# The gate's norm moved out of its input: token factors into the sigmoid's scale, weights into the gate's matrix

**Profiler page.** One profiled execution on the slowest core, in us unless ns is written; L12 is line 12 of the kernel. 1 busy time (PEld: TensorE's weight loads), 2 busy tenths in 40 slices (PEclk: granted clock), 3 DMA queues, 4 the chain that ended last, 5 costly groups with the idle time before them and its releaser, 6 DMA issues.

```text
span 757.6 us, 8676 instructions
## 1 busy us (share of the span) xinstructions
PE 738.5 (97%) x3396; PEld 607.7 (80%) x3396; DVE 470.8 (62%) x504; ACT 378.4 (50%) x508; POOL 117.8 (16%) x92
## 2 busy tenths in 40 slices
PE   7999999999999999999999999999999999998996
PEld 7888877878877888888888888888888888886785
DVE  5547885576668576546454951586356744498754
ACT  5534456644665733304565523562357326553565
POOL 1021310766455000000002000110002000100000
PEclk9999999999999999999999999999999999999999
DMA  9632223342242253101967693477627681883211
GB/s 333 182 103 85 83 84 113 125 153 85 92 159 61 80 211 122 57 29 34 382 195 166 159 278 119 113 160 252 198 56 161 198 252 55 178 235 112 88 56 55
DMA packets 48256, 107.14 MB, mean 141 GB/s; under 512 B 4692, under 2 KB 6360, under 8 KB 48216
## 3 DMA queue, kind: packets, MB, share of 16 engines
q1 hardware_dynamic: 41352, 85.59, 33.9%
q0 software_dynamic: 5632, 16.78, 12.1%
q10 hardware_dynamic: 1232, 4.23, 1.7%
HBM read 89.77 MB, written 4.23 MB: 124 GB/s over the span
## 4 chain that ended last, share of the span: by engine, by line
PE 87%; DVE 8%; issue 2%; ACT 2%; DMA 1%; SPq 0%; DVEq 0%; ACTq 0%
PE acc L1471 25%; PE acc L1473 25%; PE acc L1472 25%; PE side L1533 3%; PE side L1630 2%; PE side L1473 1%; PE side L1471 1%; PE side L1472 1%; DVE w_lo L986 1%; DVE ring_lo L1277 1%; DVE h L1349 1%; PE side L1597 1%; DVE conv L1185 1%; DVE h L1334 1%; DMA gain<-in_norm_mix_g 1%
## 5 line engine op out<-in xcount | busy, mean ns | idle before, releaser
L986 DVE TENSOR_TENSOR w_lo<-w_raw,w_hi 128x1024 fp32r<-128x1024 f32 (+1 forms) x64 | 88.5, 1390 | 32.0 <-ACT w_hi L596 31.4
L1471 PE MATMUL acc<-w_hi,a_hi 128*128 128x512 f32 x256 | 104.4, 408 | 0.0
L1473 PE MATMUL acc<-w_hi,a_lo 128*128 128x512 f32 x256 | 100.0, 391 | 0.0
L1472 PE MATMUL acc<-w_lo,a_hi 128*128 128x512 f32 x256 | 99.8, 390 | 0.0
L1471 PE MATMUL acc<-b_hi,ring_hi 128*128 128x512 f32 x256 | 99.6, 389 | 0.0
L1472 PE MATMUL acc<-b_lo,ring_hi 128*128 128x512 f32 x256 | 99.6, 389 | 0.0
L1473 PE MATMUL acc<-b_hi,ring_lo 128*128 128x512 f32 x256 | 99.6, 389 | 0.0
L663 ACT ACTIVATE ring_hi<-quarter 128x1024 fp32r<-128x1024 f32 x56 | 56.5, 1050 | 51.3 <-PE acc L1473 31.5
L596 ACT ACTIVATE w_hi<-w_raw 128x1024 fp32r<-128x1024 f32 (+1 forms) x64 | 64.8, 1026 | 34.1 <-PE acc L1473 31.3
L1277 DVE TENSOR_TENSOR ring_lo<-ring_raw,ring_hi 128x1024 fp32r<-128x1024 f32 x32 | 38.8, 1223 | 66.9 <-ACT ring_hi L663 66.8
L1277 DVE TENSOR_TENSOR ring_lo<-quarter,ring_hi 128x1024 fp32r<-128x1024 f32 x56 | 65.9, 1219 | 17.1 <-ACT ring_hi L663 17.1
(11 more groups left out here) (228 smaller groups left out, 1434.1 us busy)
## 6 DMA issues: line engine op xcount, KB each, us to landing
quarter<-in_w_ff SPq DMA_DIRECT2D x40, 512.0 KB, 4.8
w_raw<-in_w_in SPq DMA_DIRECT2D x36, 512.0 KB, 3.7
ring_raw<-in_w_ff SPq DMA_DIRECT2D x32, 512.0 KB, 5.4
quarter<-quarter POOLq DMA_DIRECT2D x24, 512.0 KB, 6.3
w_raw<-in_w_out SPq DMA_DIRECT2D x16, 512.0 KB, 3.4
h<-in_x SPq DMA_DIRECT2D x8, 512.0 KB, 4.3
seg<-cs_dram ACTq DMA_DIRECT2D x8, 512.0 KB, 3.9
quarter<-in_w_ff POOLq DMA_DIRECT2D x8, 512.0 KB, 6.4
```

The costliest lines, as they stand in the source:

```text
L986: dve.tensor_tensor(w_lo[:, half, 2 * p:2 * p + n, :], w_raw[:, p, 0:n, :], w_hi[:, half, 2 * p:2 * p + n, :].bitcast(F32), ALU.subtract). ...
L1471: pe.matmul(dst, st[0], mv[0], start=start, stop=False)
L1472: pe.matmul(dst, st[0], mv[1], start=False, stop=False)
L1473: return pe.matmul(dst, st[1], mv[0], start=False, stop=stop)
```

**Old kernel.**

| | before |
|---|---|
| time, median of 3 runs | 757.93 us (757.68 to 758.94) |
| the profiled execution: its own time, its span | 759.39 us, 757.6 us |
| PE busy | 738.5 us (97%) |
| PEld busy | 607.7 us (80%) |
| DVE busy | 470.8 us (62%) |
| ACT busy | 378.4 us (50%) |
| POOL busy | 117.8 us (16%) |
| DMA | 107.14 MB, mean 141 GB/s |
| chain that ended last | PE 87%, DVE 8%, issue 2%, ACT 2%, DMA 1% |

**Reference program.**

```python
def rmsnorm(x, g):
    return x * lax.rsqrt(jnp.mean(x * x, axis=-1, keepdims=True) + EPS) * g

h = h + (hid * hid) @ w_ff2[i]                         # hid = relu(rmsnorm(h, norm_mlp_g) @ w_ff1)
gate = jax.nn.sigmoid(rmsnorm(h, ple_norm_g[i]) @ w_gate[i])
h = h + gate * (p[i] @ w_ple_proj[i])
return rmsnorm(h, final_norm_g)
```

**Patch.** The gate's product now multiplies the transposed residual as it is. The norm's weights are loaded as eight more rows of a small constant tile that TensorE transposes into columns (`cols`), one column for each 128 channels, and the splits of the gate's matrix multiply by that column: ScalarE as the scale of its copy, VectorE in a multiply-and-subtract. A split is now one instruction for each 128 channels (128x512) where it was one for two (128x1024). The token factors are used as the scale of the sigmoid, which waits for all four of them. The broadcast load of the weights is gone, and so is the pass that wrote the normed tile. The order on ScalarE and VectorE around the last adds is changed too.

```diff
             sp.dma_start(rows[60:68, :], a["gm_bs"][0]).then_inc(rows_landed, 16)
+            sp.dma_start(rows[68:76, :], a["ple_norm_g"][0].rearrange("(i p) -> i p", p=P)).then_inc(rows_landed, 16)
...
-            load_gain(a["ple_norm_g"][0], 1)
...
             for p in range(4):
-                piece(GATE + 1, p, w_gate[:, 2 * p:2 * p + 2, 512:1024], w_raw[:, p])
+                sp.wait_ge(gate_lo, 2 * p + 2)
+                sp.dma_start(w_raw[:, p], w_gate[:, 2 * p:2 * p + 2, 512:1024]).then_inc(w_landed[p], 16)
...
+            def split_gate(b, p):
+                act.wait_ge(w_landed[p], 16 * (GATE + b + 1))
+                act.wait_ge(ff_step, STEPS * UNITS if b else product_end(UNITS - 1, "T4"))
+                for i in range(2):
+                    k = 2 * p + i
+                    act.activation(w_hi[:, 1 - b, k, :], w_raw[:, p, i, :], ACT.Copy, scale=cols[:, 68 + k:69 + k]
+                                   ).then_inc(gate_hi, 1)
...
+            for p in range(4):
+                split_gate(0, p)
             sums(2, 0)
+            xt_evac(2, 0)
             sums(2, 1)
-            split_hi(GATE, 0)
-            split_hi(GATE, 1)
-            xt_evac(2, 0)
-            split_hi(GATE, 2)
-            split_hi(GATE, 3)
             sums(2, 2)
+            xt_evac(2, 1)
             sums(2, 3)
-            xt_evac(2, 1)
...
                 if i < 2:
                     for p in (2 * i, 2 * i + 1):
-                        split_hi(GATE + 1, p)
+                        split_gate(1, p)
...
                 act.wait_ge(gate_full, i + 1)
+                act.wait_ge(rstd_ready, 8 + NS)
...
-                act.activation(conv[:, i % 2, :], acc[:, i % 4, :], ACT.Sigmoid).then_inc(gate_act, 1)
+                act.activation(conv[:, i % 2, :], acc[:, i % 4, :], ACT.Sigmoid, scale=rstd[:, 8 + j:9 + j]
+                               ).then_inc(gate_act, 1)
...
+            def split_gate(b, p):
+                for k in (2 * p, 2 * p + 1):
+                    dve.wait_ge(gate_hi, 8 * b + k + 1)
+                    dve.scalar_tensor_tensor(w_lo[:, 1 - b, k, :], w_raw[:, p, k % 2, :], cols[:, 68 + k:69 + k],
+                                             w_hi[:, 1 - b, k, :].bitcast(F32), ALU.mult, ALU.subtract
+                                             ).then_inc(gate_lo, 1)
+            def root(s):
+                dve.wait_ge(rms_ready, 8 + s + 1)
+                dve.reciprocal(rstd[:, 8 + s:9 + s], rms[:, 8 + s:9 + s]).then_inc(rstd_ready, 1)
...
-            normed(2, 0)
-            normed(2, 1)
+            split_gate(0, 0)
+            split_gate(0, 1)
             h_add(UNITS - 1, "B21")
-            split_lo(GATE, 0)
-            split_lo(GATE, 1)
+            split_gate(0, 2)
             xt_evac(2, 0)
             h_add(UNITS - 1, "B22")
-            split_lo(GATE, 2)
-            split_lo(GATE, 3)
-            normed(2, 2)
-            normed(2, 3)
+            split_gate(0, 3)
+            root(0)
+            root(1)
             xt_evac(2, 1)
+            root(2)
+            root(3)
...
             def turn_norm(n, s):
-                pe.wait_ge(xn_ready, 4 * n + s + 1)
-                if n == 2 and s == 0:
+                if n < 2:
+                    pe.wait_ge(xn_ready, 4 * n + s + 1)
+                else:
                     pe.wait_ge(h_last, len(LAST_ADDS))
-                if n == 2 and s == 1:
-                    pe.wait_ge(h_added, add_count(UNITS - 1, "B22"))
+                    pe.wait_ge(h_added, add_count(UNITS - 1, "B22" if s else "T4"))
...
                     if i % 2 == 0 and k % 2 == 0 and i < 4:
-                        split_ready(GATE + b, k // 2)
+                        pe.wait_ge(gate_lo, 8 * b + k + 2)
```

More of the change, by code:

```diff
@@ L123, in build_layer @@
         rows = sb("rows", [P, P])
-        cols = sb("cols", [P, 68])
+        cols = sb("cols", [P, 76])
         a_log = sb("a_log", [P, R])
@@ L199, in build_layer @@
         form_hi, form_lo = sem("form_hi"), sem("form_lo")
+        gate_hi, gate_lo = sem("gate_hi"), sem("gate_lo")
         t_landed = [[sem(f"t_landed{i}{p}") for p in range(2)] for i in range(2)]
@@ L585, in split_hi @@
             def split_hi(b, p):
-                half = b % 2 if b < GATE else 1 - b % 2
+                half = b % 2
                 act.wait_ge(w_landed[p], 16 * (b + 1))
[L589 to L593, removed]
+                if b >= 2:
                     act.wait_ge(acc_full, 4 * (b - 1))
@@ L610, in sums @@
                         act.wait_ge(h_added, add_count(UNITS - 1, "T4" if s < 2 else "B22"))
-                    if s >= 2:
+                    if n == 2:
+                        act.wait_ge(hid_raw, 8 * UNITS)
+                    elif s >= 2:
                         wait_filled(act, ("xt", n, s - 2, 1))
-                    elif n == 1:
+                    else:
                         for q in range(2):
                             wait_filled(act, ("pt", q))
-                    else:
-                        act.wait_ge(hid_raw, 8 * UNITS)
                 act.activation(junk.rearrange("p a n -> p (a n)"), h[:, s if n < 2 else TILES[s], :], ACT.Square,
@@ L994, in normed @@
                 dve.wait_ge(rstd_ready, i + 1)
-                slot, use = ((0, 1), (0, 3), (1, 3))[n]
-                c = s if n < 2 else TILES[s]
+                use = (1, 3)[n]
                 if s == 0:
-                    dve.wait_ge(gain_landed[slot], 16 * use)
+                    dve.wait_ge(gain_landed[0], 16 * use)
                 if n == 0:
@@ L1002, in normed @@
                     dst = tmp[:, 2 * (s % 2):2 * (s % 2) + 2, :].rearrange("p a n -> p (a n)")
-                dve.scalar_tensor_tensor(dst, h[:, c, :], rstd[:, i:i + 1], gain[:, slot, :], ALU.mult, ALU.mult
+                dve.scalar_tensor_tensor(dst, h[:, s, :], rstd[:, i:i + 1], gain[:, 0, :], ALU.mult, ALU.mult
                                          ).then_inc(xn_ready, 1)
@@ L1098, in _ @@
                     bank = wait_full(dve, "cols")
-                    freed(dve.tensor_copy(cols[:], bank[:, 0:68]), "cols")
+                    freed(dve.tensor_copy(cols[:], bank[:, 0:76]), "cols")
                 if t == 4:
@@ L1435, in _ @@
                     for p in (2 * i, 2 * i + 1):
-                        split_lo(GATE + 1, p)
+                        split_gate(1, p)
                 if i in (2, 3):
@@ L1536, in turn_norm @@
             def turn_norm(n, s):
-                pe.wait_ge(xn_ready, 4 * n + s + 1)
-                if n == 2 and s == 0:
+                if n < 2:
+                    pe.wait_ge(xn_ready, 4 * n + s + 1)
+                else:
                     pe.wait_ge(h_last, len(LAST_ADDS))
-                if n == 2 and s == 1:
-                    pe.wait_ge(h_added, add_count(UNITS - 1, "B22"))
-                src = h[:, s, :] if n == 0 else tmp[:, 2 * (s % 2):2 * (s % 2) + 2, :].rearrange("p a n -> p (a n)")
+                    pe.wait_ge(h_added, add_count(UNITS - 1, "B22" if s else "T4"))
+                src = h[:, TILES[s] if n else s, :] if n != 1 else tmp[:, 2 * (s % 2):2 * (s % 2) + 2, :].rearrange("p a n -> p (a n)")
                 for q in range(2):
@@ L1562, in _ @@
                 if t == 2:
-                    pe.wait_ge(rows_landed, 16 * 3)
-                    filled(pe.transpose(open_bank("cols")[:, 0:68], rows[0:68, :], ident[0:68, 0:68]), "cols")
+                    pe.wait_ge(rows_landed, 16 * 4)
+                    filled(pe.transpose(open_bank("cols")[:, 0:76], rows[0:76, :], ident[0:76, 0:76]), "cols")
                 if t == 4:
```

**Predicted.** TensorE was taken as the bound. Gate product 0 starting 2.9 us earlier, 1.7 us of clock and 1.7 us at gate product 1 sum to 6.3 us; less 0.2 us given back, 751.8 us, range 750.6 to 754.3.

**After the run.** Change in run time: -0.77%.

| | before | after |
|---|---|---|
| time, median | 758.43 us (757.68 to 758.94, 4 runs) | 752.83 us (751.49 to 752.99, 4 runs) |
| profiled execution: its time, its span | 759.39 us, 757.6 us | 752.80 us, 751.1 us |
| start of product B22 | 690.11 us | 689.68 us |
| start of the last matmul | 750.16 us | 743.48 us |
| the stretch between the two | 60.05 us | 53.80 us |

The ratio is 0.9923 with a 95% interval of 0.9908 to 0.9938: the kernel is 0.8% faster. The predicted time was 751.8 us, in a range of 750.6 to 754.3 us. Both kernels scatter by more than 1 us from run to run: their times fall into an earlier and a later group (757.68 and 757.93 against 758.93 and 758.94 us before; 751.49 against 752.80 to 752.99 us after).

A forecast was written before the change was run, and what follows sets the result against it.

The forecast's parts named there:

- three waits of TensorE: Idle times before the first transposes (1.30 us), gate product 0 (2.35 us) and gate product 1 (1.70 us), all for the norm.
- a stretch of low clock: After the second wait, 5 us at a granted clock of 0.66 cost 1.7 us; the clock was expected to hold.
- gave 0.2 us back: At gate product 2, the second gate half's strips arrive with only a few tenths to spare; 0.2 us given back.
- the wait before the first transposes: TensorE's 1.30 us wait for the normed tile; forecast gone, since the transposes then need only the add of T4.
- the wait before gate product 0: TensorE's 2.35 us wait for b_lo; forecast to shrink to 0.8 us, with the product starting 2.9 us earlier.
- the wait before gate product 1: TensorE's 1.70 us wait for b_lo; forecast gone, the evacuation no longer behind the next tile's square sum: 1.7 us.
- VectorE became the path: Before gate product 0, VectorE's strips, add of B21 and b_lo run from 691.2 to near 697.6; TensorE is done at 696.9.
- The feared way to the other side: At product 2, late half-width strips idle TensorE some 8 us, its clock falls, ending near 760 us; slower given 0.03.

**Why the prediction was right, and where it was off.**

**The sum was right.** The prediction added up 6.3 us from three waits of TensorE and a stretch of low clock, gave 0.2 us back and forecast 6.1 us less. From the start of the last feed-forward product (B22) to the last matmul the kernel became 6.25 us shorter (60.05 to 53.80 us); the median time went from 758.43 to 752.83 us. TensorE's work is the same in both kernels. The gate's products are numbered from 0. The waits can be counted from the traces as the time between the starts of two neighbouring matmuls less the usual 0.23 us. These are the last matmuls ahead of the three waits before:

```profile
692.61 0.39 PE L1473 MATMUL side<-ring_hi,s_lo 128*128 128x512 f32 x1
...
697.75 0.39 PE L1473 MATMUL side<-ring_hi,s_lo 128*128 128x512 f32 x1
...
708.28 0.39 PE L1473 MATMUL acc<-w_hi,b_lo 128*128 128x512 f32 x1
```

The next matmuls start at 694.30, 700.49 and 710.37 us. So the wait before the first transposes was 1.46 us and is 0; the wait before gate product 0 was 2.51 us and is 1.35; the first twelve matmuls of that product took 4.41 us and take 2.81; the wait before gate product 1 was 1.86 us and is 0. That is 1.46 + 1.16 + 1.60 + 1.86 = 6.1 us. (The idle times that the profile gives for the same waits, 1.30, 2.35, 1.18 and 1.70 us, are shorter, since the record of a matmul lasts 0.39 us and not 0.23.)

**The main cause is that less urgent work no longer stands in the queues of ScalarE and VectorE ahead of what TensorE waits for; the order alone gives 6.0 of the 6.25 us, and the fold is another way to a part of it.** The prediction put all three waits down to the norm. With the old arithmetic and only the order changed (ScalarE's four hi parts in its idle time, VectorE's last two lo parts behind b_lo, the low part of the first transposed tile, and tile 3 evacuated ahead of the square sum of the next tile) the kernel took 752.38 us, level with the change. The second and third waits and the fall of the clock were gone with the norm's pass still there; only the first wait, 1.30 us for the normed tile, was left. With the fold and the old order it took 754.88 us, because ScalarE sat idle for 9.76 us again and TensorE waited 2.97 us for b_lo.

**The two do not add up, since they remove the same idle time.** In the stretch, order alone gave 6.0 us, fold alone 4.4 us, both as built 6.25 us. The wait before gate product 1 goes with either: the order evacuates the tile before the next square sum, and the fold frees that sum from waiting for the transposes to have read the buffer tmp. The clock stayed at 1.00 with either. The wait before gate product 0 shrinks only with the order. Of the 6.1 us above, 3.46 us (clock and third wait) therefore needs either half of the change, 1.46 us (the first wait) needs the fold and 1.16 us the order. As built, b_lo still stood behind six of the eight strips that split the matrix. With b_lo put ahead of two of these the last wait went too and the stretch was 52.49 us, 1.56 us below order alone. That is the fold's own worth, about the size of the first wait. Each of these stretches is read from one trace.

**The wait before gate product 0 was forecast at 0.8 us and measured 1.18 us.** VectorE became the path, as said, and its sum was right: from the end of the add of T4 (the feed-forward product whose result the first transposes need) to the end of b_lo it took 6.3 us (690.79 to 697.10), where 6.4 us was forecast. The half-width strips start every 0.66 us, as good as the 0.64 us of the forecast. What was mis-sized is TensorE's own work: transposes and second half of B22 were priced at 1.1 + 2.75 = 3.85 us and took 3.6 us (692.56 to 696.17), since neighbouring matmuls overlap, so TensorE was there earlier to wait. The forecast also let product 0 start as b_lo ends; it starts 0.26 us later (697.10 to 697.36; 0.25 us before the change). Counted from the start of B22 the product came 2.7 us earlier, where 2.9 us was forecast. The other errors were as small and partly cancel: the clock gave 1.6 us for 1.7, the wait before product 1 1.86 us for 1.7, and the 0.2 us given back was not lost.

**On ScalarE the strips cost more than half of a full copy.** Eight take 5.02 us, 0.63 us each, where half of a full copy in a row of four is 3.91 / 8 = 0.49 us. The difference holds both the second instruction and the scale that is read from a column. The Trainium skill, "ScalarE: Activation LUTs", in the section "What ACT_TABLE_LOAD costs", says that each per-partition pointer operand adds about 93 ns to an activation; the trace agrees, with the sigmoid at 0.60 us with a constant scale and 0.69 us with the token factors as its scale. ScalarE had the time to spare, so this cost nothing.

**The clock held, as expected, and its price was right, but the reason was too simple.** The prediction took the low level in the kernel before for the result of idle time and gave 1.7 us for it. With ten dummy products in the wait ahead of gate product 0, which otherwise changed nothing, the first twelve matmuls took 2.81 us and not 4.41: 1.6 us, and the kernel took 756.05 us. But it is not the length of one wait that decides. With the fold alone TensorE waited 2.97 us at that place, longer than the 2.35 us of the kernel before, and the clock stayed at 1.00. The kernel before had another wait of 1.30 us some 4 us ahead, the folded one had none. Which pattern of idle time makes it fall stays open, and so does whether it falls in every execution: each case was seen in one trace, and one untraced execution of the kernel before took 756.10 us, 1.6 us less than the next lowest of the runs beside it.

**The loss at gate product 2 did not come.** The 0.2 us given back for the second half's strips was not needed: no wait shows there. The feared way to the other side, with some 8 us of idle time at that product, did not happen either.

**What to carry to other kernels.**

When a change removes work and also reorders queues, run the reordering by itself first: here moving ScalarE's splits into its 9.8 us of idle time and VectorE's less urgent ones behind the evacuation gave 6.0 of the 6.25 us with the old arithmetic. Ask of every instruction ahead of the one that TensorE waits for when its own result is needed; one swap of two lines removed the last 1.3 us. Folding a norm's factors into a later scale then pays by the wait that it takes off the path, 1.5 to 1.6 us here, and not by the sum of all waits around it.

**What the runs showed of the hardware.**

TensorE's granted clock has two levels in these traces, 1.2 and 2.4 GHz: matmuls of 512 columns start every 0.43 us in the low stretch, which is 512 columns at 1.2 GHz, and every 0.23 us elsewhere, a little more than the 0.21 us of 512 columns at 2.4 GHz. The Trainium skill, "TensorE: Matmul & The Clock Gate", in "Part 1: The HAM clock gate", names the same two levels. The clock fell in the kernel before half a microsecond after gate product 0 had begun, behind idle times of 1.30 and 2.35 us with 4 us of work between them, and was up again by 704.4 us while TensorE worked on; it did not fall behind a single wait of 2.97 us, nor behind 1.31 and 1.71 us with the ten dummy products between them. Products of constants whose result is thrown away were enough to hold it, and so a kernel with more work on TensorE was faster than the kernel before. The start of the kernel shows the same two levels: in the one trace where all twenty dummy products behind the first transposes ran at the high level (2.40 us, against 3.15 to 3.95 us), B22 started 1.3 to 1.7 us earlier than in the five others.
